# Scale as columns, small transfers ahead of token blocks, and a stacked gate product in a decoder step

### Which function is being tuned?

```python
shift, scale, gate = jnp.split(silu(c) @ w_ada + b_ada, 3, axis=-1)
h = x * (1 + scale[:, None, :]) + shift[:, None, :]
cq, ckv, kr, g_mla, gq, gk, gv, glr, g_gla = jnp.split(h @ w_in, offs, axis=-1)
q = rms_norm(cq, q_norm_g) @ w_uq
ckv, kr = rms_norm(ckv, kv_norm_g), apply_rope(kr, cos, sin)
log_a = log_sigmoid(glr @ w_gate_up + b_gate) / 16      # forget gate, rank 16
mla = attention(q, ckv, kr) * silu(g_mla)
gla = rms_norm(gla_chunked(gq, gk, gv, log_a)) * silu(g_gla)
x = layer_norm(alpha * x + gate * (concat(mla, gla) @ w_out))
```

### Which lines change?

The scale is computed as columns: the weight is the stationary operand and the two conditions are the moving one, so that the copy and the fold go. The first upper-by-upper product waits for the upper halves alone, and the two upper weight halves of a part are taken one by one. The constants are loaded after part 1. The four late_in transfers are issued ahead of the token blocks 0, 1, 3 and 4, and no longer behind the wait for hO. The gate's product is stacked: 50 rows (upper, lower, upper, and two for the bias) against split weights, in one pass in place of two; VectorE prepares its operands.

```diff
@@ loads
-            load(cst[:], a["cst"], "cst_in")
             for part in range(1, 4):
                 load_scale(part)
                 load_w_a(part)
                 load_x(1536 * part, 1536, f"w_a_x_in{part}")
+                if part == 1:
+                    load(cst[:], a["cst"], "cst_in")
...
-            for i, parts in ((2, 12), (5, 24), (6, 28), (7, 32), (0, 32), (1, 32), (3, 32), (4, 32)):
+            def load_tokens(i, parts):
                 sp.wait_ge(S("U_lo"), parts)
-                if i in (0, 1, 3, 4):
-                    sp.wait_ge(S("hO_ready"), 1)
                 load(x_tok[:, i, :], a["x_tok"][:, i, :], "x_tok_in")
+
+            load_tokens(2, 12)
+            load_tokens(5, 24)
+            load_tokens(6, 28)
+            load_tokens(7, 32)
             sp.wait_ge(S("z_parts"), len(BLOCK_PARTS))
             load(g_q, a["q_norm_g"].to_broadcast([P, QR]), "late_in")
             load(g_gla, a["gla_norm_g"].to_broadcast([P, GW]), "late_in")
             load(state, a["state"], "late_in")
             load(turned[0:32], a["turned"][0:32, :].rearrange("p (a m) -> p a m", a=2), "late_in")
+            sp.wait_ge(S("hO_ready"), 1)
+            for i in (1, 3, 4, 0):
+                load_tokens(i, 32)
             load(w_uq, a["w_uq"], "w_uq_in")
             load(w_c[2], a["w_c2"], "w_c_in2")
@@ TensorE
-                pe.wait_ge(S("U_lo"), u + 1)
+                pe.wait_ge(S("U_lo") if u else S("U_hi"), u + 1)
                 for k2 in range(2):
                     k = 2 * part + k2
                     if i == 0:
-                        pe.wait_ge(S("w_lo_ready"), k + 1)
+                        pe.wait_ge(S("w_hi_ready"), k + 1)
                     hi, lo = hT_hi[:, u % 8, k2, :], hT_lo[:, u % 8, k2, :]
                     mm(out, hi, w_hi[k], start=(k == 0), stop=False)
+                    if i == 0:
+                        pe.wait_ge(S("w_lo_ready"), k + 1)
                     mm(out, hi, w_lo[k], start=False, stop=False)
+                    if u == 0:
+                        pe.wait_ge(S("U_lo"), 1)
                     last = mm(out, lo, w_hi[k], start=False, stop=(k == KT - 1))
...
-                turn(banks[0:GR, b, 2 * P:3 * P], zA[:, i, Z_GL:ZW]).then_inc(S("T1_done"), 1)
+                pe.wait_ge(S("gl_ready"), 1 if i < 4 else i // 2)
+                turn(banks[0:GL3, b, 2 * P:3 * P], gl3[:, i, :]).then_inc(S("T1_done"), 1)
...
-                mm(banks[:, 6, 0:GK], glT[i % 2], w_gu[:]).then_inc(S("gate_done"), 1)
+                mm(banks[:, 6, 0:GK], glT[i % 2], w_gu3).then_inc(S("gate_done"), 1)
...
-                rows_of(6 + part % 2, cs, w_scale[part], 256, lambda k: f"scale_in0{k // 4}" if part == 0 else f"scale_in{part}").then_inc(
-                    S("scale_rows"), 1)
-
-            def scale_fold(part):
-
-                pe.wait_ge(S("pack_in"), 16)
-                pe.wait_ge(S("rows_sc"), part + 1)
-                by_columns(lambda j, c, n: banks[32 * j:32 * j + 32, 6 + part % 2, 480 + n * c:480 + n * c + n],
-                           rows_sc[:, 256 * part:256 * part + 256], 2, fold).then_inc(S("scale_folded"), 1)
+                for k in range(KT):
+                    pe.wait_ge(S(f"scale_in0{k // 4}" if part == 0 else f"scale_in{part}"), 16)
+                    for c in range(2):
+                        last = mm(banks[:, 6 + part % 2, 480 + 2 * c:482 + 2 * c], w_scale[part][:, k, P * c:P * c + P], cs[:, k, 0:2],
+                                  start=(k == 0 and c == 0), stop=(k == KT - 1 and c == 1), running=True)
+                last.then_inc(S("scale_columns"), 1)
 
             scale_part(0)
-            scale_fold(0)
             for u in range(24):
                 z_part(u)
-                if u < 18 and u % 6 == 2:
+                if u < 18 and u % 6 == 3:
                     scale_part(u // 6 + 1)
-                if u < 18 and u % 6 == 3:
-                    scale_fold(u // 6 + 1)
@@ ScalarE
-            scale_copied(0)
             for part in range(4):
-                weights_hi(part)
+                weights_hi_of(2 * part)
                 if part == 0:
                     turned_hi(0)
+                weights_hi_of(2 * part + 1)
...
                 if part < 3:
-                    scale_copied(part + 1)
                     turned_hi(6 * part + 6)
@@ VectorE
+            def gates_in(i, j):
+
+                dve.wait_ge(S("zA_ready"), j)
+                gl = zA[:, i:j, Z_GL:ZW]
+                step(v.tensor_copy(gl3_parts[:, i:j, 0:2 * GR].rearrange("p n (two g) -> p n two g", two=2),
+                                   gl.unsqueeze(2).to_broadcast([P, j - i, 2, GR])))
+                settle()
+                v.tensor_tensor(gl3_parts[:, i:j, 2 * GR:3 * GR], gl, gl3_parts[:, i:j, 0:GR], ALU.subtract).then_inc(S("gl_ready"), 1)
...
+            step(v.tensor_copy(w_gu_hi, w_gu[0:GL3]))
+            settle()
+            step(v.tensor_tensor(w_gu_lo, w_gu[0:GL3], w_gu_hi, ALU.subtract))
+            settle()
+            step(v.tensor_scalar(w_gu_lo, w_gu_lo, gate_rows[:, 1:2], None, ALU.mult))
+            settle()
+            step(v.scalar_tensor_tensor(out=w_gu3, in0=w_gu_hi, scalar=gate_rows[:, 0:1], in1=w_gu_lo, op0=ALU.mult, op1=ALU.add))
...
+            gates_in(0, 4)
             latent(0)
...
+            gates_in(4, 6)
+            gates_in(6, 8)
             latent(4)
```

More of the change, by code:

```diff
@@ L39 @@
 LN_EXP_SET = 6
+GL3 = 3 * GR + 2
 Z_CKV, Z_KR, Z_GL, ZW = GK, GK + KVR, GK + KVR + ROPE, GK + KVR + ROPE + GR
@@ L53 @@
 for _name, _n in (("ident", P), ("after", P), ("pick0", P), ("pick1", 64), ("cossin", 2), ("blockmask", 4),
-                  ("sel", H), ("sel_g", H), ("sub", 1), ("vbias", T)):
+                  ("sel", H), ("sel_g", H), ("sub", 1), ("gate_rows", 2), ("vbias", T)):
     CST[_name] = (_at, _n)
@@ L105, in core_constants @@
     put("sub", (r % SUBS)[:, None])
+    low = ((r >= GR) & (r < 2 * GR)) | (r == GL3 - 1)
+    put("gate_rows", np.stack([~low, low], 1))
     there = np.arange(T) <= core
@@ L248, in hybrid_step @@
         zA = cut(ZA, 0, T, ZW)
-        rows_sc, rows_sh, zsb_a = cut(ZA, 0, D), cut(ZA, D, D), cut(ZA, 2 * D, ZW)
+        rows_sh, zsb_a = cut(ZA, D, D), cut(ZA, 2 * D, ZW)
         shW = cut(RG, 0, ZW)
         la_r = [cut(RG, 432 + GK * j, GK) for j in range(2)]
-        la_hi, la_lo = ([cut(RG_parts, 7600 + GK * n, GK)] + [cut(RG_parts, 5296 + 3 * GK * n + GK * j, GK) for j in range(3)] for n in range(2))
+        la_hi, la_lo = ([cut(RG_parts, 7616 + GK * n, GK)] + [cut(RG_parts, 5296 + 3 * GK * n + GK * j, GK) for j in range(3)] for n in range(2))
         after_r, sums_r = cut(RG_parts, 6832, P), cut(RG_parts, 3248, (LEVELS + 1) * P)
@@ L261, in hybrid_step @@
         zneg, zmin = ([cut(RG, at + GK * j, GK) for j in range(2)] for at in (1968, 2480))
-        glT = [cut(RG, 2992 + P * j, P, rows=slice(0, NOPE)) for j in range(2)]
+        glT = [cut(RG_parts, 2992 + P * j, P, rows=slice(0, GL3)) for j in range(2)]
+        gl3, gl3_parts = (cut(r, 6960, T, GL3) for r in (RG, RG_parts))
+        w_gu3 = cut(RG_parts, 7360, GK, rows=slice(0, GL3))
+        w_gu_hi, w_gu_lo = (cut(RG_parts, at, GK, rows=slice(0, GL3)) for at in (1968, 2480))
         sums = cut(RG, 3248, (LEVELS + 1) * P)
@@ L555, in gate @@
                 if i == 0:
-                    pe.wait_ge(S("w_gu_in"), 16)
                     pe.wait_ge(by_dve, at("s_zT"))
@@ L1274, in turned_hi, with weights_hi_of @@
                 f(hT_hi[:, u % 8], x_part(i, part), ACT.Copy).then_inc(S("U_hi"), 1)
[L1276 to L1284, removed]
+            def weights_hi_of(k):
+                act.wait_ge(S("sc_ready"), k // 2 + 1)
+                w_a_arrived(act, k // 2)
+                f(w_hi[k], w_a[:, k, :], ACT.Copy, scale=sc[:, k, 0:1]).then_inc(S("w_hi_ready"), 1)
             def plain_out(i):
@@ L1333, in turned_out @@
                 b = 4 + i % 2
-                f(glT[i % 2][0:GR], banks[0:GR, b, 2 * P:3 * P], ACT.Copy).then_inc(S("T1_copied"), 1)
+                f(glT[i % 2], banks[0:GL3, b, 2 * P:3 * P], ACT.Copy).then_inc(S("T1_copied"), 1)
                 f(ckvT[:, P * i:P * i + P], banks[:, b, 0:P], ACT.Copy).then_inc(S("T1_copied"), 1)
@@ L1576, in _ @@
             for j in range(2):
-                v.memset(glT[j], 1.0).then_inc(S("set"), 1)
+                v.memset(gl3[:, 4 * j:4 * j + 4, 3 * GR:GL3], 1.0).then_inc(S("set"), 1)
             def turned_lo(u):
@@ L1585, in scale_out @@
             def scale_out(part):
-                dve.wait_ge(S("scale_folded"), part + 1)
+                dve.wait_ge(S("scale_columns"), part + 1)
                 dve.wait_ge(S("pack_in"), 16)
@@ L1590, in scale_out, with weights_lo_of @@
                                        in1=by_slice(1)[:, ks], op0=ALU.add, op1=ALU.add).then_inc(S("sc_ready"), 1)
[L1592 to L1598, removed]
+            def weights_lo_of(k):
+                w_a_arrived(dve, k // 2)
```

(15 more changed lines are left out.)

### What does the profiler show before the change?

The page is one execution under the profiler, slowest core; times in us unless marked ns, Lnnn a source line. Parts: engine busy times, 40 slices in busy tenths (PEclk is TensorE's granted clock), DMA queues, the critical chain, the costliest instruction groups (busy, mean ns, idle before and its releaser), DMA issues.

```text
span 255.9 us, 4884 instructions; the slowest of 8 cores (249.6 to 255.9 us)
## 1 busy us (share of the span) xinstructions
PE 229.0 (89%) x1921; PEld 162.7 (64%) x1921; DVE 116.4 (46%) x281; ACT 102.2 (40%) x250; POOL 48.7 (19%) x104
## 2 busy tenths in 40 slices
PE   0479999999999948899999989999999999999980
PEld 0177789956644423547878974867784887855650
DVE  0043246121945706184066536646581745631175
ACT  4235237123678513383251024646882444300010
POOL 2000000006676634332380410002000000000000
PEclk9999999999999995899999999999999999999995
DMA  6999999949999997000008199096222993000002
GB/s 105 313 300 327 311 343 325 316 181 269 274 271 319 268 309 304 20 1 3 0 0 330 22 386 332 3 223 46 103 75 56 351 309 120 4 0 0 3 0 83
DMA packets 9430, 44.82 MB, mean 175 GB/s; under 512 B 1760, under 2 KB 2752, under 8 KB 7232
## 3 DMA queue, kind: packets, MB, share of 16 engines
q1 hardware_dynamic: 8960, 41.89, 53.2%
q0 software_dynamic: 448, 2.62, 2.7%
HBM read 43.64 MB, written 0.87 MB: 174 GB/s over the span
## 4 chain that ended last, share of the span: by engine, by line
PE 73%; DMA 11%; DVE 5%; SPq 5%; POOL 2%; ACT 2%; issue 2%; DVEq 0%; POOLq 0%; ACTq 0%
PE banks L493 60%; PE banks L946 9%; DMA s_RW<-turned 8%; PE banks L496 5%; SPq L403 5%; DMA s_RA<-w_scale 3%; POOL s_hO L1172 1%; ACT s_RH_parts L1258 1%; POOL s_hO L1174 1%; DVE s_RA L1980 1%; DVE s_small L1982 1%; DVE s_RA L1978 1%; DVE s_RA L1994 0%; DVE s_RH_parts L1857 0%; DVE s_RA L1999 0%
## 5 line engine op out<-in xcount | busy, mean ns | idle before, releaser
L493 PE MATMUL banks<-s_RA_parts,s_RH_parts 128*128 128x432 f32 x192 | 42.9, 378 | 2.7 <-DVE s_RH_parts L1583 2.7
L493 PEld LDWEIGHTS banks<-s_RA_parts,s_RH_parts 128*128 128x128 f32 x192 | 36.9, 197 | 7.3 <-DVE s_RH_parts L1583 2.8
L1583 DVE TENSOR_TENSOR s_RH_parts<-s_RX,s_RH_parts 128x256 fp32r<-128x256 f32 x32 | 11.6, 421 | 22.5 <-ACT s_RH_parts L1258 22.5
L946 PE MATMUL banks<-s_RB_parts,s_RA_parts 128*128 128x256 f32 x112 | 21.8, 293 | 0.0
L946 PEld LDWEIGHTS banks<-s_RB_parts,s_RA_parts 128*128 128x128 f32 x112 | 17.3, 190 | 1.4 <-DVE s_RX_parts L1722 0.8
L493 PE MATMUL banks<-s_RB,s_hO 128*128 128x512 f32 x32 | 18.1, 683 | 0.0
L946 PE MATMUL banks<-s_RB_parts,s_RX_parts 128*128 128x256 f32 x56 | 15.8, 282 | 0.0
L493 PE MATMUL banks<-s_RB,s_qt_mix 128*128 128x256 f32 (+1 forms) x48 | 14.9, 458 | 0.0
L493 PE MATMUL banks<-s_RH,s_hO 128*128 128x512 f32 x32 | 14.6, 599 | 0.0
L1258 ACT ACTIVATE s_ZA<-banks 128x256 f32<-128x256 f32 (+2 forms) x8 | 3.7, 466 | 27.1 <-PE banks L493 27.0
L1258 ACT ACTIVATE s_RG<-banks 128x512 f32<-128x512 f32 (+2 forms) x20 | 8.9, 459 | 12.9 <-PE banks L493 7.2
(11 more groups left out here) (278 smaller groups left out, 430.9 us busy)
## 6 DMA issues: line engine op xcount, KB each, us to landing
s_RB<-w_shift SPq DMA_DIRECT2D x4, 1024.0 KB, 24.4
s_RB<-w_c SPq DMA_DIRECT2D x2, 2048.0 KB, 14.4
s_RX<-x_tok SPq DMA_DIRECT2D x8, 512.0 KB, 20.5
s_RH<-w_c SPq DMA_DIRECT2D x2, 2048.0 KB, 16.1
s_RB<-w_gatec SPq DMA_DIRECT2D x2, 2048.0 KB, 12.7
s_RB<-w_out SPq DMA_DIRECT2D x2, 2048.0 KB, 13.8
s_RA<-w_scale SPq DMA_DIRECT2D x3, 1024.0 KB, 17.3
s_RX<-x_T SPq DMA_DIRECT2D x3, 768.0 KB, 20.6
```

Source lines behind the costliest of these rows:

```text
L493: return nc.tensor.matmul(out, lhsT, rhs, start=start, stop=stop, skip_group_check=running)
L946: last = nc.tensor.matmul(out, v, w, start=(first and n == 0), stop=(i == T - 1 and k % 2 == 1 and n == 2), skip_group_check=True)
L1583: v.tensor_tensor(hT_lo[:, u % 8], x_part(i, part), hT_hi[:, u % 8], ALU.subtract).then_inc(S("U_lo"), 1)
```

### What were the times without the change?

| | before |
|---|---|
| median of 3 timed runs | 256.88 us |
| profiled execution, its own time | 257.48 us |
| its span (core 4, the slowest) | 255.9 us |
| spans of cores 0 to 7 | 255.3, 249.6, 251.4, 255.1, 255.9, 253.0, 251.0, 254.6 us |
| granted clock of cores 0 to 7 | 0.981, 0.995, 0.989, 0.981, 0.976, 0.987, 0.994, 0.985 |
| busy TensorE, VectorE, ScalarE, GpSimd | 229.0, 116.4, 102.2, 48.7 us |
| DMA share and rate, 80 to 90 us | 0.95, 285 GB/s |
| granted clock, 90 to 100 and 100 to 110 us | 0.85, 0.80 |

### Did it help?

Run time went up by 5.0%.

| | before | after |
|---|---|---|
| median of 4 timed runs | 256.28 us | 274.45 us |
| ratio after to before | | 1.0505, 95% interval 1.0405 to 1.0606: slower |
| profiled execution, its own time | 257.48 us | 269.78 us |
| its span (slowest core) | 255.9 us (core 4) | 267.9 us (core 1) |
| spans of cores 0 to 7 | 249.6 to 255.9 us | 264.3, 267.9, 257.9, 261.8, 259.4, 265.6, 267.4, 261.3 us |

In two of the four executions after (279 us) and one of the four before (276 us) one die ran at a lower clock: both medians hold them, and the ratio leaves them out and compares 269.8 and 268.2 us with 255.6 to 256.9 us.

The account below looks back on a forecast made before the run. Two stretches matter: the start, before the projection, and TensorE running dry around 92 us. The last core goes from about 256 to 249.6 less 1.3 and 1.5, some 247; with a timed run's offset 248.5 us, range 244.5 to 252.5.

Parts of the forecast that it names:

- A pass with a full stationary at 60 ns, so 1.9 us a part, as before, and no change.: Scale by columns: 32 full stationaries a part, estimated at 60 ns each from the fold's 25 ns; 1.9 us a part, no change.
- The clock.: Near 92 us: clock 0.80 over 100 to 110 us after the idle stretch, slow work up to about 104 us estimated at 3 us.
- A projection that begins 1.3 us earlier.: At the start: copy and fold go, first product needs no lower half; projection begins earlier than 14.20 us, 1.3 us taken.
- The bound that the prediction named: At the start: the load of the tokens, estimated at some 12.5 us, then limits when the projection can begin.
- Nearly all of the 7.5 us goes.: Near 92 us, slowest core: 4.50 us idle and 3 us slow work nearly all go, as small transfers land near 88.5 us.
- the prediction's own rival: Near 98 us: the next projection's weights become the wait, the clock falls again, 253 us; no chance of its own given.
- A gate at a quarter of its cost, 4 us in all, of which 1.5 count.: Gates: one split-operand pass at a quarter of 0.72 us replaces 0.70 us; 4 us of TensorE, 1.5 credited for added VectorE work.

### Why was the prediction wrong?

The main cause: computing the scale as columns makes 128 passes of TensorE that each load a full fp32 stationary for two moving columns. They take longer than the rows and the fold that they replace, and behind them the clock falls to 0.50. The kernel before with this edit alone took 272.5 us, 1.049 of its time; the whole change took 1.0505 of it; the changed kernel with only the rows put back took 0.9936.

- **A pass with a full stationary at 60 ns, so 1.9 us a part, as before, and no change.** This step failed. A pass took 113 ns at full clock (3.63 us for 32) and 218 ns in the first part (6.96 us for 32), so a part took 3.6 to 4.6 us, and 7.0 the first. "As before" did not hold either: from start to next start, rows and fold together took 1.24 us in a later part. The 60 ns were 2.4 times the fold's 25 for four times the columns, and no reason was given for less than four. Four would not have been enough: the fold's passes took 25 ns each in the first part and 19 ns later (0.31 us for 16), and a full pass costs nine times that in the first part and six times later. In the kernel, successive products of the fold go to different groups of 32 columns of the array. The Trainium skill, "TensorE: Matmul & The Clock Gate", Part 3, says that products on different column groups run side by side, so the fold's row would have an overlap in it that full stationaries lack; the rows agree in direction, and no run here tested it. The Trainium skill, "TensorE: Matmul & The Clock Gate", in "LDWEIGHTS (loading the stationary operand)", puts a load at its columns over 1.2 GHz, an estimate of 107 ns for 128; the 113 ns at full clock agree with it, the 218 ns of the first part do not.
- **The clock.** The prediction counted a fall of the clock only behind idle stretches, and put it at nothing in this stage without a reason. From the start of the projection at 16.15 us TensorE was never idle in this stage, and yet the clock fell to 0.50 behind scale parts, which cost the projection 5.2 us on the slowest core and made later scale parts longer too. With 32 moving columns in place of 2, and passes as long as before (3.65 us a part), the ratio is 1.0142, and the mean clock of the eight cores over 24 to 60 us is 0.96, for 0.88 with narrow columns alone on the same chip. That shows that the narrow moving operand brings most of the falls, and not the loads alone. How the loss divides is less sure. By the slowest core's trace, of the 15.8 us by which the stage ends late, 8.7 are the passes (1.95 net in the first part, and three times 2.24 at full clock) and 7.1 the clock (5.2 in the projection, 1.9 in two later parts). By ratios (1.0505 narrow, 1.0142 wide, 0.9936 with rows) 3.6 points are the clock and 2.1 the passes. But the first of these was not taken on the chip of the other two; on that chip the clock in the dense projection was lower with rows; and with rows TensorE waits 5.75 us for weights further on, which hides a part of what the passes cost.
- **A projection that begins 1.3 us earlier.** In the changed kernel it begins 1.95 us later, since the first scale part takes 6.96 us. With rows put back it begins at 13.12 us, where the kernel before with only its loads reordered, on the same chip, has 13.93. A part of these 0.8 us is an earlier fold. The idle stretch between fold and projection fell from 2.69 us in both kernels that wait for the lower halves to 2.13 us, and to 2.31 on another chip: so by these single profiles the use of upper halves gives 0.4 to 0.6 us. The bound that the prediction named, the load of the tokens at some 12.5 us, held: with rows put back ScalarE waits for it until 12.65 us.
- **"Nearly all of the 7.5 us goes."** This step failed too. The wait for the small transfers went, and it was handed on: the prediction's own rival had the weights of the next projection, behind the same bytes, as the next wait. The kernel before with the load order alone changed took 0.9968 of its time: TensorE waits 2.56 us for the third piece of the weights, up to 105.38 us, and the eight passes behind it take 5.40 us for 3.60 at full clock. With rows put back and the shorter gates it comes there 3 us sooner, waits 5.75 us, and starts at 105.34. The prediction had that outcome at 253 us, as the strongest way to end not faster. It is what happened, and the gain was smaller still, 0.3 to 0.6%. In the kernel before, these weights landed at 102.7 us and were needed at 108.57; with the loads reordered they land at 105.3. So some 3 us could be won ahead of them, by the slowest cores of two chips, and what was won beyond that became idle time. With these weights ahead of the token blocks too, the ratio was 0.9815.
- **A gate at a quarter of its cost, 4 us in all, of which 1.5 count.** Two passes in 0.70 us became one pass of 0.38. From start to next start a gate takes 0.32 us for 0.63, half and not a quarter, some 2.5 us in eight gates. It is real on TensorE and, in the kernel with rows put back, worth nothing that can be told apart, since it ends in the wait for the weights: that kernel has 0.9936 (0.9904 to 0.9968), the one with the load order alone 0.9968 (0.9932 to 1.0004).

### What carries over to other kernels?

Price a matmul with few moving columns by its stationary, and take that price from a row with the same width and the same number of column groups in use; a packed row has its overlap in it. A busy TensorE can still lose its clock: read the granted clock behind every run of narrow products, not only behind gaps. And a stage that ends late can hold back the loads that wait for it. When a load is moved up a full queue, look at what was behind it and when that is needed next; the gain is only what is left after that wait.

### What did the runs show of the hardware?

- 32 passes with 128-wide fp32 stationaries and 2 moving columns took 3.63 us at full clock; with 32 moving columns they took 3.65 us. Thirty more columns were nearly free, and with them the clock fell less.
- The first scale part ran at half the rate of a later one (6.96 us for 3.63), and so did the first row products (8 passes in 1.08 us, later 16 in 1.07), though the granted clock reads 1.00 from the start of the span. So the profile's clock is no guide to this first stretch.
- On the chip that ran the rows put back, the dense projection had a clock of its own kind. With no wait near, the slowest core shows 0.81 over 28 to 30 and 46 to 52 us (rows below), and all eight cores have 0.92 to 0.95 over 24 to 60 us. The kernel before in its own profile, and rows with the weights moved up on another chip, have 1.00 on all eight cores there. The Trainium skill, "TensorE: Matmul & The Clock Gate", Part 1, tells of a limiter of a whole die at 13/16, 0.8125, under dense products on three or more of its cores. The 0.81 agrees, the 1.00 of the other profiles, with the same products on all cores, does not; no run here tested the cause.

```profile
46.00:48.00 2.00, 2.00 (x10) 1.97 (x10) 0.57 (x2) 0.09 (x1) 0.00 (x0) 0.81 0.98 317
48.00:50.00 2.00, 2.00 (x10) 1.97 (x10) 0.00 (x0) 0.00 (x0) 0.00 (x0) 0.81 0.97 257
50.00:52.00 2.00, 2.00 (x10) 1.97 (x10) 0.00 (x0) 0.00 (x0) 0.00 (x0) 0.81 0.98 319
```
